# A decoder trunk's weight stream: four raw slots and eight split chunks in place of six and six

**Profiler page.** How to read it: one execution, slowest core, us unless ns; L and a number is a source line. 1 busy time by engine, 2 the same in 40 slices (tenths; PEclk the granted TensorE clock), 3 DMA queues, 4 the chain that set the end, 5 groups by cost and what they waited for, 6 DMA issues and landing times.

```text
span 1169.8 us, 15565 instructions
## 1 busy us (share of the span) xinstructions
PE 1117.0 (95%) x5528; PEld 834.1 (71%) x5528; DVE 891.3 (76%) x1133; ACT 647.8 (55%) x809; POOL 123.2 (11%) x160
## 2 busy tenths in 40 slices
PE   7999999799999999999999899999999999999994
PEld 5777777477776777777775888878867777777772
DVE  5254556867689999999999462454689999999997
ACT  5123444511257888888884321232357888888872
POOL 3000000112122000000004100000121000000022
PEclk9999999989999999999999899999989999999998
DMA  8642222220259999999998433233159999999984
GB/s 310 191 135 73 81 81 73 83 79 1 72 173 363 385 405 392 402 404 399 408 410 288 159 110 106 72 108 108 73 188 370 395 398 405 397 398 410 406 315 165
DMA packets 77605, 286.43 MB, mean 245 GB/s; under 512 B 16648, under 2 KB 16648, under 8 KB 61165
## 3 DMA queue, kind: packets, MB, share of 16 engines
q1 hardware_dynamic: 65212, 241.64, 54.3%
q0 software_dynamic: 8608, 30.95, 8.1%
q10 hardware_dynamic: 3728, 13.11, 2.8%
HBM read 266.79 MB, written 20.20 MB: 245 GB/s over the span
## 4 chain that ended last, share of the span: by engine, by line
PE 83%; DVE 12%; issue 2%; ACT 1%; POOL 1%; DMA 1%; DVEq 0%; POOLq 0%; SPq 0%; ACTq 0%; PEldq 0%
PE ps L1689 25%; PE ps L1691 24%; PE ps L1690 24%; DVE w_split L966 3%; DVE x_sb L1395 2%; PE ps L2028 1%; DVE arena L1332 1%; DVE arena L987 1%; PE ps L1941 1%; PE ps L1896 1%; PE ps L1777 1%; DVE arena L1160 1%; PE ps L1962 1%; PE ps L1664 1%; PE ps L2052 1%
## 5 line engine op out<-in xcount | busy, mean ns | idle before, releaser
L966 DVE TENSOR_TENSOR w_split<-ring,w_split 128x1024 fp32r<-128x1024 f32 x452 | 540.0, 1220 | 80.1 <-ACT w_split L622 68.6
L622 ACT CAST w_split<-ring 128x1024 fp32r<-128x1024 f32 x452 | 470.9, 1051 | 184.6 <-PE ps L1691 181.4
L1689 PE MATMUL ps<-w_split,hT 128*96 128x512 f32 (+2 forms) x976 | 387.5, 397 | 8.4 <-DVE hT L1451 4.0
L1691 PE MATMUL ps<-w_split,hT 128*96 128x512 f32 (+2 forms) x976 | 380.3, 390 | 0.0
L1690 PE MATMUL ps<-w_split,hT 128*96 128x512 f32 (+2 forms) x976 | 380.2, 390 | 0.0
L1689 PEld LDWEIGHTS ps<-w_split,hT 128*96 128x96 f32 (+1 forms) x976 | 163.9, 168 | 72.1 <-issue 8.5
L1691 PEld LDWEIGHTS ps<-w_split,hT 128*96 128x96 f32 (+1 forms) x976 | 163.6, 168 | 60.2
L1690 PEld LDWEIGHTS ps<-w_split,hT 128*96 128x96 f32 (+1 forms) x976 | 164.1, 168 | 54.1
L1689 PE MATMUL ps<-hT,w_split 128*128 128x512 f32 (+1 forms) x384 | 146.1, 381 | 2.1 <-PE ps L1691 1.5
L1690 PE MATMUL ps<-hT,w_split 128*128 128x512 f32 (+1 forms) x384 | 143.7, 374 | 0.0
L1691 PE MATMUL ps<-hT,w_split 128*128 128x512 f32 (+1 forms) x384 | 143.6, 374 | 0.0
(11 more groups left out here) (246 smaller groups left out, 889.8 us busy)
## 6 DMA issues: line engine op xcount, KB each, us to landing
ring<-in_exp_w_gate SPq DMA_DIRECT2D x64, 1024.0 KB, 10.5
ring<-in_exp_w_up SPq DMA_DIRECT2D x64, 1024.0 KB, 10.4
ring<-in_exp_w_down SPq DMA_DIRECT2D x64, 1024.0 KB, 10.9
ring<-in_w_in_even SPq DMA_DIRECT2D x14, 1024.0 KB, 11.1
y_rows_dram<-arena ACTq DMA_DIRECT2D x32, 384.0 KB, 7.0
ring<-in_w_in_odd SPq DMA_DIRECT2D x12, 1024.0 KB, 6.8
ring<-in_w_out_even SPq DMA_DIRECT2D x4, 1024.0 KB, 4.9
h_rows_dram<-arena POOLq DMA_DIRECT2D x8, 512.0 KB, 4.1
```

Source lines behind the costliest of these rows:

```text
L622: s.copy(hi_of(c), raw(c)).then_inc(hi_ready, 1)
L966: v.tensor_tensor(lo_of(c), raw(c), hi_of(c).bitcast(F32), ALU.subtract).then_inc(lo_ready, 1)
L1689: mm(out, a[0], b[0], start=start, stop=False)
L1691: return mm(out, a[0], b[1], start=False, stop=stop)
```

**Starting point.**

- time, median of 3 runs: 1165.65 us (1164.91 to 1169.02)
- the profiled execution: 1171.51 us, its span 1169.8 us
- TensorE matmul busy: 1117.0 us (95%)
- VectorE, ScalarE busy: 891.3 us (76%), 647.8 us (55%)
- bytes moved: 286.43 MB, mean 245 GB/s
- chain that ended last: PE 83%, DVE 12%; of it `w_split` on DVE 3%
- expert weights, 1 MB issues to landing: 10.4 to 10.9 us (gate, up, down)
- `w_in_odd`, `w_out_even`, 1 MB issues to landing: 6.8 us, 4.9 us

**Reference program.**

```python
def hier_moe(h, wg, bg, we, be, w_gate, w_up, w_down):
    t = h.reshape(-1, D)
    ...                       # top-1 group of 4, then top-2 experts in it -> combine (tokens x 16)
    out = jnp.zeros_like(t)
    for e in range(N_EXPERTS):
        y = (jax.nn.silu(t @ w_gate[e]) * (t @ w_up[e])) @ w_down[e]
        out = out + combine[:, e:e + 1] * y
    return out.reshape(Bn, S, D)

def reference(x, ...):
    for layer in range(DEPTH):                      # DEPTH = 2
        h = rmsnorm(x, norm_mix[layer])
        if layer % 2 == 0:
            y = even_mixer(h, w_in_even[e], w_out_even[e], ...)   # 4 mLSTM heads, 4 differential-attention heads
        else:
            y = conv_mixer(h, w_in_odd[o], conv_w[o], w_out_odd[o])
        x = x + y
        h = rmsnorm(x, norm_ffn[layer])
        x = x + hier_moe(h, ..., exp_w_gate[layer], exp_w_up[layer], exp_w_down[layer])
    return rmsnorm(x, norm_final)
```

**Change tried.** The ring of raw slots goes from six to four and the ring of split chunks from six to eight; the memory of both together stays as it was. The wait of ScalarE on a slot is counted by the new number of slots in a turn of the loop, and the small loads stay ahead of the fourth piece. The places at which the programs call `splits` are not changed.

```diff
 PIECE = 4
-RING = 6
-SPLIT_RING = 6
+RING = 4
+SPLIT_RING = 8
 CHUNK = 1024
...
             for k, c in enumerate(even_cols):
-                if k == RING // 2:
+                if k == 3:
                     load_small(sp)
                 load(k, cols(w_even, c))
...
                 for c in range(split[0], min(upto, CHUNKS)):
                     n = c // 2
-                    act.wait_ge(slot_landed[n % RING], plus(16 * (n // RING + 1), i, 32))
+                    act.wait_ge(slot_landed[n % RING], plus(16 * (n // RING + 1), i, 16 * 12 // RING))
                     if c >= SPLIT_RING:
                         act.wait_ge(chunk_done, plus(c - SPLIT_RING + 1, i, 24))
                     s.copy(hi_of(c), raw(c)).then_inc(hi_ready, 1)
```

**Outcome.** Slower: a run takes 1.8% more time than it did.

With four raw slots and eight split chunks the kernel took 1185.88 us (1185.01 to 1188.15), against 1165.28 us before: 20.6 us slower, a ratio of 1.0178 with a 95% interval of 1.016 to 1.0195. The profiled execution's span is 1184.2 us.

What follows compares the result with a forecast made beforehand. TensorE set the pace before; with four slots the loads, through landing and splitting, would bound the expert stages. 1165.65 + 11 - 1 gave about 1176 us; predicted 1175 us, range 1162 to 1202 us.

Steps and rivals of the forecast that it cites:

- That the loads would set the pace: Expert stages: four slots at TensorE's pace leave 8.2 us to land, below the shortest landing seen, 9.0 us.
- Landing 8.5 us, a hold of 3.5 us, a round of 12.0 us, 18.0 us an expert: Raw ring, expert stages: landing shrinks from 11.0 to 8.5 us, splitting two chunks takes at least 3.5 us; 0.43 us more an expert.
- the 8.2 us that the prediction itself took as enough: Four-slot raw ring: time left to land in a round of 11.7 us at TensorE's pace.
- The landing of 4.9 to 6.8 us that the prediction took for a short queue: Mixers' loads: their landing times, cited as a sign that landing shrinks with fewer slots outstanding.
- 11 us for 26 experts: Expert stages: 0.43 us more an expert over some 26 experts adds about 11 us.
- 1 us to be won by two more split chunks: Split ring: a longer reserve for TensorE smooths late landings but mends no lower rate; 1 us allowed as gain.
- the 10 us that were forecast: Whole kernel: 11 us lost in the experts less 1 us from split chunks, from 1165.65 to about 1176 us.
- The strongest way to the other side: Raw ring: landing below 8.2 us, TensorE keeps 17.57 us an expert, about 1165 us; within 0.5% was given 0.36.

**Why the time rose by twice what was forecast.**

**The main cause.** The kernel lost 20.6 us because the raw ring lost two slots; the split ring has little or no part in it. With four raw slots and the split ring left at six the kernel took 1182.51 us against 1164.56, 18 of those 20.6 us. With four slots the loads set the pace, 18.1 us an expert in the first stage at 387 GB/s, while TensorE wants 17.57 us. What limits them is how fast the DMA engines move the weights with all other traffic, and not a fixed time to land: when each slot was given back 1.06 us sooner, a load took 1.0 us longer to land and the pace stayed at 18.04 us; and when a quarter of the columns of the result rows was stored and nothing else changed, four slots gave TensorE its 17.57 us again.

What six slots have that four lack is shown in part only. In the kernel before a load took 11.0 us to land; if a slot is then held 4.0 us, as with three and four slots, some 2.6 us of the round of 17.57 us were to spare, and TensorE was busy in all of the 220 us from 380 to 600 us. With six slots, and TensorE and VectorE relieved in the second stage so that only the loads could set the pace, an expert there took 17.90 us at 398 GB/s. The kernel before nevertheless kept 17.57 us at 401 GB/s through stages of 16 experts, and a reserve of filled slots explains at most a third of that: behind a first rise from 7.7 to 10.5 us in the first two experts' time, a load's landing rose only to 11.4 us over eight more (0.11 us an expert), while loads at 17.90 us would have fallen back by 0.33 us an expert. Why six slots move more when TensorE sets the pace than when the loads do stays open. In the kernel after the splits waited for loads from the start of the stage (four times, 5.0 us, from 345 to 365 us), and TensorE kept its pace for three steps before the loads' pace came through.

**That the loads would set the pace: right.** The prediction held that a shorter ring leaves too little time to land and that ScalarE would wait for loads. It did: before, the splits waited 125 times for TensorE from 380 to 600 us and not once for a load; after, 47 times for a load and twice for TensorE.

**Landing 8.5 us, a hold of 3.5 us, a round of 12.0 us, 18.0 us an expert: right in the sum, wrong in the parts.** Landing fell to 8.1 us, under the 8.2 us that the prediction itself took as enough, and the ring was dry all the same, since the hold, the rest of the round of some 12.1 us until the slot is loaded again, is 4.0 us. That the errors of the two parts cancel is luck. With three slots the same hold stands beside a landing of 5.9 us: 9.9 us a round, 19.9 us an expert, 1249.49 us in all. With four, landing and hold can't be added as if each stood by itself: when each low part was made to take 0.69 us in place of 1.22, landing grew from 8.2 to 9.2 us and the loads stayed at 18.04 us an expert. The landing of 4.9 to 6.8 us that the prediction took for a short queue left out the largest group of the mixers' loads, `w_in_even`, 14 loads at 11.1 us on the same page.

**11 us for 26 experts: somewhat too small.** Between TensorE's first and last transposes of gathered tokens in a stage (eight matmuls once an expert, the marks of its pace) the two stages lost 13.0 us. The loss fell on 22 steps, 11 in each stage, at 0.56 us a step in the first and 0.68 in the second, not 0.43; one step took 19.33 us.

**The term that was missing: the end of a stage.** The prediction counted experts in the middle only and put nothing for the ends; this is the step that failed. From the last mark to the end of the first four additions of results 34.03 us became 36.96 in the first stage, 2.9 us more: VectorE came to the additions 1.8 us later, and then waited twice for the gather of the results, for which it had not waited before. The DMAs on the results' rows took 8.4 us to land from 600 to 640 us, 6.5 before, while the next layer's first loads ran. That the two collide was seen in the order of time and not tried by itself. The second stage's end lost 2.25 us. So the ends cost 5.2 us where the sum had none.

**1 us to be won by two more split chunks: none was seen.** The kernels with four slots and eight or six split chunks took 1.0178 and 1.0145 of the time before, with intervals that overlap. At the first mark of the first stage both had begun 44 low parts, as the kernel before had: the programs call the splits where six places allowed it, so the two more gave no longer reserve there.

Together the 2.0 us of the steps, the 5.2 us of the ends and this 1 us make up 8.2 of the 10.6 us between the 10 us that were forecast and the 20.6 us measured; the rest is not placed.

**The strongest way to the other side** said that with landing below 8.2 us the ring never runs dry and the time stays near 1165 us. Landing did get there; what the reasoning lacked is the longer hold, which left 7.7 us to land at TensorE's pace, and that the DMA engines had no rate to spare for it: with 1.0 us more to land they still gave an expert in 18.04 us.

The Trainium skill, page "DMA: Bandwidth & Descriptors", section "Issuing engines are not separate DMA queues", says that transfers started by ScalarE, SyncE or GpSimd end up on the same 16 DMA engines and interleave. The trace agrees: 0.29 MB an expert less on ScalarE's queue gave the weights on SyncE's queue their pace back, 17.57 us in place of 18.0.

What stays open, beside the collision at the stage's end, is the difference between the 401 GB/s of the kernel before and the 395 to 398 GB/s that six slots gave when nothing else limited. No run has five slots.

**What to carry to other kernels.**

Before a prefetch ring is cut, work out what time the shorter round leaves a load to land, and ask whether the loads, with all other traffic of the stage, come faster than they are used. When both are within some 3%, as here (18.1 us with four slots against 17.57), a shorter queue does not make up for the slots, and a consumer that never waits doesn't show a rate to spare. If memory must go, cut the slots finer first: the same 4 MB as eight slots of one chunk took 1173.62 us, 9 us above the kernel before in place of 20.6. And count the end of a stage apart from its middle: here the two ends cost 5.2 us.

**What the runs showed of the hardware.**

The DMA share read 1.02 in the expert stages at 387, 398 and 401 GB/s alike, so it told that the engines were occupied and not how much they moved. With 2.7 slots of 1 MB under way (four slots, landing 8.1 us) and with 5 (six slots that only the loads paced, landing 14.9 us) the rate was 387 and 398 GB/s: nearly twice the bytes under way gave 3%. With 3.8 (six slots paced by TensorE, landing 11.0 us) it was 401 GB/s, so the bytes under way alone do not set it. With 1.8 (three slots, 5.9 us) it fell to 356 GB/s at a share of 0.98.
